# State transposes, first weight split, small loads and first row loads of the compression moved into the prompt scan

**Trace summary.** The page is one execution under the profiler, slowest core; times in us unless marked ns, Lnnn a source line. Parts: engine busy times, 40 slices in busy tenths (PEclk is TensorE's granted clock), DMA queues, the critical chain, the costliest instruction groups (busy, mean ns, idle before and its releaser), DMA issues.

```text
span 3111.8 us, 57668 instructions
## 1 busy us (share of the span) xinstructions
PE 2992.3 (96%) x22398; PEld 2796.7 (90%) x22398; DVE 1101.2 (35%) x1885; ACT 1012.9 (33%) x1979; POOL 1122.0 (36%) x910
## 2 busy tenths in 40 slices
PE   8999999988987889998999999999999999999998
PEld 7999977776955658997999999999999999999998
DVE  3155330027435553126222222222222233434444
ACT  4222322244343663226222222222222223434433
POOL 2444323343010223335434434434434443344333
PEclk9999999998998899998999999999999999999999
DMA  6333343331555004433222222222222222222234
GB/s 189 84 81 81 85 129 91 92 90 39 108 177 109 1 2 135 152 107 106 81 82 83 81 81 84 81 82 84 81 81 84 81 81 81 83 83 81 81 109 143
DMA packets 385851, 285.39 MB, mean 92 GB/s; under 512 B 95603, under 2 KB 322003, under 8 KB 384396
## 3 DMA queue, kind: packets, MB, share of 16 engines
q1 hardware_dynamic: 383620, 279.04, 31.8%
q10 hardware_dynamic: 2112, 4.72, 0.4%
HBM read 259.98 MB, written 31.97 MB: 94 GB/s over the span
## 4 chain that ended last, share of the span: by engine, by line
PE 85%; ACT 4%; DVE 4%; issue 3%; SPq 3%; POOL 1%; DMA 0%; POOLq 0%; DVEq 0%; ACTq 0%; PEldq 0%
PE ps L2375 17%; PE ps L1770 15%; PE ps L1772 15%; PE ps L1771 14%; PE ps L2273 7%; PE ps L1830 3%; PE ps L1831 3%; PE ps L1832 3%; SPq L564 2%; PE ps L2238 1%; PE ps L2204 1%; ACT scores_p L975 1%; ACT pT_prompt L986 1%; PE ps L2128 1%; PE ps L2217 1%
## 5 line engine op out<-in xcount | busy, mean ns | idle before, releaser
L1712 POOL TENSOR_TENSOR w_lo<-w_raw,w_hi 128x512 fp32r<-128x512 f32 x572 | 740.3, 1294 | 1108.1 <-ACT w_hi L1080 626.6
L1770 PE MATMUL ps<-hT_hi,w_hi 128*128 128x288 f32 x3520 | 1048.7, 298 | 1.0 <-DVE hT_lo L1143 0.6
L1771 PE MATMUL ps<-hT_lo,w_hi 128*128 128x288 f32 x3520 | 1041.5, 296 | 0.0
L1772 PE MATMUL ps<-hT_hi,w_lo 128*128 128x288 f32 x3520 | 1037.8, 295 | 0.0
L1772 PEld LDWEIGHTS ps<-hT_hi,w_lo 128*128 128x128 f32 x3520 | 665.9, 189 | 0.0
L1770 PEld LDWEIGHTS ps<-hT_hi,w_hi 128*128 128x128 f32 x3520 | 662.4, 188 | 3.0 <-DVE hT_lo L1143 0.8
L1771 PEld LDWEIGHTS ps<-hT_lo,w_hi 128*128 128x128 f32 x3520 | 664.0, 189 | 0.0
L1080 ACT ACTIVATE w_hi<-w_raw 128x512 fp32r<-128x512 f32 x328 | 208.3, 635 | 813.9 <-PE ps L1772 813.9
L1645 POOL TENSOR_TENSOR w_lo<-w_raw,w_hi 128x512 fp32r<-128x512 f32 x176 | 233.1, 1324 | 416.9 <-ACT w_hi L760 416.9
L760 ACT ACTIVATE w_hi<-w_raw 128x512 fp32r<-128x512 f32 x258 | 162.9, 631 | 611.1 <-PE ps L1772 229.6
L743 DVE TENSOR_TENSOR act_lo<-ffn_act_T,act_hi 128x576 fp32r<-128x576 f32 x172 | 218.2, 1269 | 320.0 <-ACT act_hi L736 319.9
(11 more groups left out here) (385 smaller groups left out, 3615.3 us busy)
## 6 DMA issues: line engine op xcount, KB each, us to landing
w_raw<-in_ffn_w_gate SPq DMA_DIRECT2D x172, 256.0 KB, 2.9
w_raw<-in_ffn_w_up SPq DMA_DIRECT2D x172, 256.0 KB, 2.9
w_raw<-in_ffn_w_down SPq DMA_DIRECT2D x172, 256.0 KB, 3.0
w_raw<-in_w_in SPq DMA_DIRECT2D x144, 256.0 KB, 2.8
w_raw<-in_w_out SPq DMA_DIRECT2D x64, 256.0 KB, 3.2
w_raw<-in_w_in SPq DMA_DIRECT2D x64, 128.0 KB, 2.8
cmp_rows<-in_cache_kv SPq DMA_DIRECT2D x64, 128.0 KB, 3.1
kv_rows<-in_cache_kv SPq DMA_DIRECT2D x32, 256.0 KB
```

Source lines behind the costliest of these rows:

```text
L1712: pool.tensor_tensor(w_lo[:, u % 2, :], w_raw[:, u % 4, :], w_hi[:, u % 2, :].bitcast(F32), ALU.subtract).then_inc(lo_done, 1)
L1770: pe.matmul(o, W[0], X[0], start=(k == 0), stop=False)
L1771: pe.matmul(o, W[0], X[1], start=False, stop=False)
L1772: i = pe.matmul(o, W[1], X[0], start=False, stop=(k == KT - 1))
```

**Old kernel.**

| | us |
|---|---|
| median of 3 runs (lowest to highest) | 3111.39 (3107.76 to 3112.82) |
| profiled execution, its own time | 3113.56 |
| profiled execution, span of the trace | 3111.8 |
| TensorE busy | 2992.3 (96%) |
| VectorE busy | 1101.2 (35%) |
| ScalarE busy | 1012.9 (33%) |
| GpSimd busy | 1122.0 (36%) |

**Reference program.**

```python
def step(h, inp):                      # ssd_scan, one chunk
    xc, ac, bc, cc = inp
    acum = jnp.cumsum(ac, axis=1)
    ...
    y = jnp.einsum('bijg,bijgr,bjgrp->bigrp', cb, decay, xc)
    y = y + jnp.einsum('bign,bgrpn->bigrp', cc, h) * jnp.exp(acum)[..., None]
    h = (h * jnp.exp(acum[:, -1])[..., None, None]
         + jnp.einsum('bjgn,bjgrp->bgrpn', bc, xc * to_end[..., None]))
    return h, y
...
    hid = ... einsum('bnsgd,sdh->bngh', ch[:, 1:] + pe2[1], w12[1]) + b1   # compress
    return jnp.einsum('bngh,hd->bngd', jax.nn.gelu(hid), w2) + b2
...
    kc = compress(kv[:, :, 0], cmp_pe[0], cmp_w1[0], cmp_b1[0], cmp_w2[0], cmp_b2[0], n_cmp)
    vc = compress(kv[:, :, 1], cmp_pe[1], cmp_w1[1], cmp_b1[1], cmp_w2[1], cmp_b2[1], n_cmp)
```

**Modification.**

- The transposes of the state come behind unit 16 of the scan, those of the convolution rows in two halves behind units 17 and 18, each with its copy on VectorE.
- The split of the first weight goes in eight parts: the high parts on ScalarE in units 3 to 10, the low parts on VectorE in units 4 to 11.
- The copies of the B rows go from ScalarE to VectorE.
- The loads of the weight, of the small parameters and of the prompt's rows are issued at the start of the scan; several tiles lie elsewhere for it.
- The one-hot load comes ahead of the third sample's rows, the bias rows behind the first two hidden products; the idle products (keep_busy) between are dropped.

The core of the diff (left out: the other tiles' places, and counts of semaphores that follow from it):

```diff
...
-        cso = at("conv_out", [27, XBC], RA + 30720)
-        hso = at("state_out", [128, 8, 128], RA + 47104)
+        cso = at("conv_out", [27, XBC], RA + 4096)
+        hso = at("state_out", [128, 8, 128], RA)
...
-        oh = at("onehot_sb", [33, BL], RA + 18432)
+        oh = at("onehot_sb", [33, BL], XF + 11520)
...
             sp.dma_start(ngb[:], dram(A["ssm_norm_g"], 0, [[0, 128], [1, 1024]])).then_inc(ld_ssd, 16)
+            for a in range(2):
+                sp.dma_start(w1p[:, a], dram(A["cmp_w1"], a * 262144, [[128, 128], [16384, 16], [1, 128]])).then_inc(ld_w1, 16)
+            sp.dma_start(tab[0:32, :], A["rel_table"]).then_inc(ld_c, 16)
+            sp.dma_start(pes, A["cmp_pe"].rearrange("l a (s q) d -> (l a s) (q d)", q=2)).then_inc(ld_c, 16)
+            sp.dma_start(w2t, dram(A["cmp_w2"], 0, [[64, 128], [8192, 2], [1, 64]])).then_inc(ld_c, 16)
+            sp.dma_start(b1t, dram(A["cmp_b1"], 0, [[1, 128], [128, 2]]), allow_slow_non_contiguous=True).then_inc(ld_c, 16)
+            for a in range(2):
+                sp.dma_start(cs[64 * a:64 * a + 64, 130:131], dram(A["cmp_b2"], 0, [[1, 64], [1, 1]])).then_inc(ld_c, 16)
+            sp.dma_start(b2v, dram(A["cmp_b2"], 64, [[0, NCMP], [1, 64]])).then_inc(ld_c, 16)
+            sp.wait_ge(kv_stored, 64)
...
+            def prompt_rows(p, q):
...
+                src = O["kv_prompt"].rearrange("l b t s g d -> (l b t) (s g) d")[128 * p:128 * p + 128].rearrange("(i q) x d -> i x q d", q=2)[:, 0:8]
+                sp.dma_start(craw[64 * (p % 2):64 * (p % 2) + 64, 0, p // 2][:, :, q, :], src[:, :, q, :]).then_inc(slot_loaded[0], 16)
...
+            for p in range(4):
+                for q in range(2):
+                    prompt_rows(p, q)
...
                              kvt[8 * q:8 * q + 8, 4, 1024:1536]).then_inc(out_stored, 16)
-            for a in range(2):
-                sp.dma_start(w1p[:, a], dram(A["cmp_w1"], a * 262144, [[128, 128], [16384, 16], [1, 128]])).then_inc(ld_w1, 16)
-            sp.wait_ge(fin_copied, 2)
+            sp.wait_ge(fin_copied, 1)
+            sp.dma_start(dram(O["ssm_prompt"], 0, [[STATE, 128], [16384, 8], [1, STATE]]), hso[:]).then_inc(ssd_stored, 16)
+            sp.wait_ge(fin_copied, 3)
...
             sp.dma_start(O["ssm_conv_sample"].rearrange("l b k c -> (l b k) c"), cso[3:27, :]).then_inc(ssd_stored, 16)
-            sp.dma_start(dram(O["ssm_prompt"], 0, [[STATE, 128], [16384, 8], [1, STATE]]), hso[:]).then_inc(ssd_stored, 16)
...
             sp.wait_ge(phase, 12)
-            sp.dma_start(oh[:], A["onehot"]).then_inc(ld_c, 16)
-            sp.dma_start(tab[0:32, :], A["rel_table"]).then_inc(ld_c, 16)
-            sp.dma_start(pes, A["cmp_pe"].rearrange("l a (s q) d -> (l a s) (q d)", q=2)).then_inc(ld_c, 16)
-            sp.dma_start(w2t, dram(A["cmp_w2"], 0, [[64, 128], [8192, 2], [1, 64]])).then_inc(ld_c, 16)
-            sp.dma_start(b1t, dram(A["cmp_b1"], 0, [[1, 128], [128, 2]]), allow_slow_non_contiguous=True).then_inc(ld_c, 16)
-            for a in range(2):
-                sp.dma_start(cs[64 * a:64 * a + 64, 130:131], dram(A["cmp_b2"], 0, [[1, 64], [1, 1]])).then_inc(ld_c, 16)
-            sp.dma_start(b2v, dram(A["cmp_b2"], 64, [[0, NCMP], [1, 64]])).then_inc(ld_c, 16)
-            sp.wait_ge(kv_stored, 64)
+            sp.wait_ge(ld_c, 112)
...
             ckv = A["cache_kv"].rearrange("l n t s g d -> (l n) (t s g d)")
-            sp.wait_ge(ssd_stored, 48)
             for k, s in enumerate(CORD):
+                if k == 0:
+                    continue
                 if k == 3:
+                    sp.dma_start(oh[:], A["onehot"]).then_inc(ld_c, 16)
...
                     dst = craw[64 * (p % 2):64 * (p % 2) + 64, k % 4, p // 2]
-                    if s < 8:
-                        src = ckv[bass.ds(pages[s][p], 1), :].rearrange("n (i q x d) -> (n i) x q d", q=2, x=16, d=HD)[:, 0:8]
-                    else:
-                        src = O["kv_prompt"].rearrange("l b t s g d -> (l b t) (s g) d")[128 * p:128 * p + 128].rearrange("(i q) x d -> i x q d", q=2)[:, 0:8]
+                    src = ckv[bass.ds(pages[s][p], 1), :].rearrange("n (i q x d) -> (n i) x q d", q=2, x=16, d=HD)[:, 0:8]
...
                 act.wait_ge(tokT_ready, G + 1)
-                dst = xsk[0:n, t, 512 * b:512 * b + 512] if b < 2 else Bk[0:n, t, :]
-                act.activation(dst, ps[0:n, G % 6, :], ACT.Copy).then_inc(tokT_evac, 1)
+                if b < 2:
+                    act.activation(xsk[0:n, t, 512 * b:512 * b + 512], ps[0:n, G % 6, :], ACT.Copy).then_inc(tokT_evac, 1)
...
                     decay_weights(w + 2)
+                if w == 3:
+                    act.wait_ge(ld_w1, 32)
+                if 3 <= w < 11:
+                    a, j = (w - 3) // 4, 4 * ((w - 3) % 4)
+                    act.activation(w1h[:, a, j:j + 4], w1p[:, a, j:j + 4], ACT.Copy).then_inc(prep_hi, 1)
...
-            act.wait_ge(ld_w1, 32)
-            for a in range(2):
-                act.activation(w1h[:, a], w1p[:, a], ACT.Copy).then_inc(prep_hi, 1)
...
             act.wait_ge(prep_mm, 1)
-            act.activation(brow[:, 0:512], ps[0:NH, 0, :], ACT.Copy)
-            act.activation(brow[:, 512:BL], ps[0:NH, 1, 0:BL - 512], ACT.Copy).then_inc(rb_ready, 1)
-            act.wait_ge(prep_mm, 2)
...
                 act.activation(gact[:, a, 0:n], ps[:, 2 + a, 0:n], ACT.Gelu_apprx_tanh, bias=hb[:, a:a + 1]).then_inc(gelu_done, 1)
+                if x == 1:
+                    act.wait_ge(prep_mm, 2)
+                    act.activation(brow[:, 0:512], ps[0:NH, 6, :], ACT.Copy)
+                    act.activation(brow[:, 512:BL], ps[0:NH, 7, 0:BL - 512], ACT.Copy).then_inc(rb_ready, 1)
...
             dve.tensor_copy(yoff[:], yos)
+            for t, (t0, n) in enumerate(TILES):
+                dve.wait_ge(tokT_ready, 3 * t + 3)
+                dve.tensor_copy(Bk[0:n, t, :], ps[0:n, (3 * t + 2) % 6, :]).then_inc(cm_ready, 1)
...
                     out_unit(w - 1)
...
-            dve.wait_ge(few_T, 5)
+                if 4 <= w < 12:
+                    a, j = (w - 4) // 4, 4 * ((w - 4) % 4)
+                    dve.wait_ge(prep_hi, w - 3)
+                    dve.tensor_tensor(w1l[:, a, j:j + 4], w1p[:, a, j:j + 4], w1h[:, a, j:j + 4].bitcast(F32), ALU.subtract).then_inc(w1_lo_done, 1)
+                if w == 18:
+                    dve.wait_ge(z_done, 4)
+                    dve.wait_ge(sT_ready, 3)
+                    dve.tensor_copy(hso[:].rearrange("p (a s) n -> p a (s n)", a=2), ps[:, 6:8, :]).then_inc(fin_copied, 1)
+                if w >= 19:
+                    b = 1024 * (w - 19)
+                    dve.wait_ge(z_done, 12)
+                    if w == 19:
+                        dve.wait_ge(sT_ready, 4)
+                    else:
+                        dve.wait_ge(few_T, 5)
+                    dve.tensor_copy(cso[:, b:b + 1024].rearrange("p (b c) -> p b c", b=2), ps[0:27, 6:8, :]).then_inc(fin_copied, 1)
             dve.wait_ge(ss2_ready, 20)
-            dve.tensor_copy(cso[:].rearrange("p (b c) -> p b c", b=4), ps[0:27, 0:4, :]).then_inc(fin_copied, 1)
-            dve.tensor_copy(hso[:].rearrange("p (a s) n -> p a (s n)", a=2), ps[:, 4:6, :]).then_inc(fin_copied, 1)
...
             dve.reciprocal(ss2, ss2).then_inc(inv_ready, 1)
-            for a in range(2):
-                dve.wait_ge(prep_hi, a + 1)
-                dve.tensor_tensor(w1l[:, a], w1p[:, a], w1h[:, a].bitcast(F32), ALU.subtract).then_inc(w1_lo_done, 1)
...
                 t0, n = TILES[t]
-                if G >= 6:
-                    pe.wait_ge(tokT_evac, G - 5)
+                if t >= 2:
+                    if b < 2:
+                        pe.wait_ge(tokT_evac, 2 * (t - 2) + b + 1)
+                    else:
+                        pe.wait_ge(cm_ready, 4 + t - 1)
...
                 i.then_inc(tokT_ready, 1)
-            pe.wait_ge(tokT_evac, 15)
+            pe.wait_ge(tokT_evac, 10)
+            pe.wait_ge(cm_ready, 9)
...
                 ssd_out(w)
-            pe.wait_ge(unit_done, 20)
-            for k in range(XT):
-                pe.transpose(ps[0:27, k // 4, 128 * (k % 4):128 * (k % 4) + 128], cst[:, k, :], ident)
-            for k in range(8):
-                i = pe.transpose(ps[:, 4 + k // 4, 128 * (k % 4):128 * (k % 4) + 128], hst[:, 128 * k:128 * k + 128], ident)
-            i.then_inc(few_T, 1)
+                if w == 16:
+                    pe.wait_ge(unit_done, 16)
+                    for k in range(8):
+                        i = pe.transpose(ps[:, 6 + k // 4, 128 * (k % 4):128 * (k % 4) + 128], hst[:, 128 * k:128 * k + 128], ident)
+                    i.then_inc(sT_ready, 1)
+                if 17 <= w < 19:
+                    pe.wait_ge(fin_copied, w - 16)
+                    for k in range(8):
+                        i = pe.transpose(ps[0:27, 6 + k // 4, 128 * (k % 4):128 * (k % 4) + 128], cst[:, 8 * (w - 17) + k, :], ident)
```

(41 more changed lines are left out.)

**After the run.** New time over old: 1.0052, so slower.

The changed kernel is slower by half a per cent: 3129.06 us median of 13 runs (3118.49 to 3134.90), against 3110.17 us for the kernel before in the same runs; ratio 1.0052, 95% interval 1.0039 to 1.0065, so about 16 us (12 to 20; the two medians lie 18.9 us apart). A hidden product is, in what follows, one of the compression's groups of products with its first weight.

The account below looks back on a forecast made before the run. The prediction took VectorE to bound the prompt scan, and the chain of waits through row issues on one queue to bound the compression. Scan +9 us and -2 us after it made +7 us: 3118 us, range 3108 to 3127.

Parts of the forecast that it names:

- Most of the head start is lost at that wait; a less crowded queue may give 2 us back: Load queue after the scan: row issues start 11 us sooner, mostly lost waiting for the bias store; 2 us gained.
- the -2 us of this step: Stretch after the scan: the less crowded load queue was to give 2 us back, entered as -2 in the sum.
- The first hidden product comes about 8 us after the last copy: Start of the compression: first hidden product about 8 us after the scan's last copy, instead of 18 us.
- The split on VectorE costs 5 to 8 us: Eight scan units: the weight split's subtraction on VectorE, 4.49 us if undisturbed, takes 5 to 8 us beside GpSimd.
- The transposes inside the last units cost 5 us more than they save: Last scan units: three serial steps of transposes and copies hold up the next unit's scores, net cost 5 us.
- 1.5 were forecast: Before the scan: moving five copies of B rows from ScalarE to VectorE starts the scan 1.5 us earlier.
- The sum for the scan, given as +9 us: Scan and its copies: with split, B-row copies and transposes together, they end about 9 us later.
- The other side: Whole kernel: additions fit VectorE's idle 6 us, the tail overlaps, first hidden product 10 us sooner, end near 3101 us.

**Why the prediction was half right.**

The prediction had the direction, and it named the wait in the load queue, but it forecast +7 us, where the change costs about 16 us (3129.06 us measured, ratio to the kernel before 1.0052, 1.0039 to 1.0065); the measured median lies 2 us above its range of 3108 to 3127.

**Main cause.** The rows of the third to the eighth sample wait in the load queue behind the store of the bias rows, and the change puts these bias rows behind the second hidden product (the second group of products with the compression's first weight), which besides runs at half the clock. The third sample's rows go out 37.3 us after the last copy of the scan (799.76 - 762.44) instead of 25.6 (783.52 - 757.95), and TensorE waits 6.5 instead of 0.7 us for rows. With this store alone moved behind the fourth sample's rows the kernel took 3121.3 us instead of 3129.1 (ratio to before 1.0027, 1.0011 to 1.0044), and the rest of the compression, from the end of the first two hidden products on, 75.5 instead of 83.3 us (74.2 before). With the twelve idle products (the dropped calls of keep_busy) alone put back it took 3123.9 us (1.0038, 1.0022 to 1.0053), and that rest stayed at 82.4 us. Each of these two intervals still overlaps that of the changed kernel. With both edits it took 3112.1 us (0.9992, 0.9975 to 1.0009): the loss is gone.

**"Most of the head start is lost at that wait; a less crowded queue may give 2 us back": the step that failed.** The prediction saw the new chain (one-hot load, bias product, second hidden product, store, rows) and priced it as no later than before, counted from the scan's end (25.5 us), and put the stretch behind the scan at 2 us less than before. It did not ask at which clock the hidden products would run once the idle products in front of them were dropped: the first two took 27.2 us, from the first product to the first one of 256 columns (13.7 before), all of it at a granted clock of 0.50. At the 15.1 us that they took at 1.00 the chain would have come out at about 25 us, as priced (an estimate, 37.3 - 27.2 + 15.1). But the idle products that brought this clock back took their own time: with them the first hidden product began 15.7 us after the last copy instead of 7.3, and the third sample's rows went out after 33.5 us (797.70 - 764.16). So the -2 us of this step were +11.8 us (117.9 against 106.1 us from the last copy of the scan to the end of the compression).

**The first hidden product comes about 8 us after the last copy: right.** It came 7.3 us after it (769.75 - 762.44), and at an earlier time than before (769.75 against 776.17 us), though the scan ended later. The head start was real; the clock and the wait for rows took more than it gave.

**The split on VectorE costs 5 to 8 us: too large.** It was 7.2 us of work, more than the 4.49 us before, as forecast. But the step from the gating of unit 3 to that of unit 11, units counted from 0, took 36.4 us in both traces (690.26 to 726.67, and 690.63 to 726.98 before): VectorE's busy time in it rose from 30.9 to 35.0 us, so the additions fell mostly into its idle time. In part this is luck, as the length of this step moves with the granted clock. With the unchanged scan it took 36.35 us at a mean clock of 0.81 (the kernel before) and 33.2 at 0.95 (that without its idle products); with the split 36.4 at 0.91 (the kernel after) and 38.1 at 0.82 (the one with both edits). In the pair at like clocks, 0.81 and 0.82, the split costs 1.8 us, not 5 to 8.

**The transposes inside the last units cost 5 us more than they save: right in mechanism, too large.** The three steps run one after the other as described, and the scan with its copies took 98.4 instead of 92.8 us. The first gating of the scan came 17.3 us after its first transpose instead of 18.1, 0.8 us earlier where 1.5 were forecast. Of the 5.7 us (unrounded) by which the scan is longer, 0.9 arose up to the gating of unit 14, 2.1 from there to that of unit 15, and 2.7 from there to the last copy. The 2.1 us go with the clock: this one step took 5.0 us at 0.50 instead of 2.9 at 1.00, and in the kernel before without idle products, whose scan is unchanged, 5.2 at 0.50. The last stretch, with the steps inside the units, took 17.9 us at 0.50 (three traces) and 16.1 at 0.64 (bias store later); with them behind the last unit 15.2 to 15.8 us at 0.60 to 0.65 (three traces). So at like clocks the steps cost 0.3 to 0.9 us in these traces; whether they also keep the clock down is not shown. Put back behind the last unit (with the store later and the idle products back), the scan fell from 98.2 to 95.9 us, but the clock of that stretch was 0.61 instead of 0.50, and the time did not move beyond its interval (0.9992 both times). The sum for the scan, given as +9 us (its own terms add up to 8.5 to 11.5), was thus +5.7 us in the trace, and about 4 of these go with a lower clock.

**The other side (3101 us, if VectorE's additions fall into its idle time and the tail overlaps)** did not come: the first condition held in the main in this trace, the second did not, and the clock was not among the conditions.

**What to carry to other kernels.**

Before a step is moved, follow what its product releases: here a small store that one in-order load queue waits for was put behind more work, and 6 of 8 samples' rows behind it. A wait in a shared queue belongs right before the first transfer that needs it, or behind those that do not. A start that is earlier on the time axis is worth what the engine's clock makes of it: look at the granted clock of the stretch in which the moved work will run, and count the filler that is dropped along with a wait, but test that by itself: put back, it cost 10.1 us of start here and gave 12.1 us.

**What the runs showed of the hardware.**

The clock did not rise under steady products. In the changed kernel TensorE was busy for 16.00 of 16 us from 776 to 792 us, mostly with products of 160 columns, and the granted clock stayed at 0.50 (1.2 GHz) from 740 to 800 us; the products were 256 columns wide from 797 us on, and from 800 to 804 us the clock was 0.99. With the later store it was the same (0.50 from 750 to 796 us). The Trainium skill, page "TensorE: Matmul & The Clock Gate", section "What you observe", tells that sustained matmul activity brings the full clock; in these two traces that does not hold. But in the kernel before without idle products the same kind of products began at 0.50 at 776.45 us, and the clock was at 1.00 by 780 us; there the trace agrees with the page of the Trainium skill. What tells the two apart no run here shows. It isn't chance of one execution: over the runs the median granted clock of the whole kernel is 0.974 for the changed one (13 runs) and for the one with the later store (12), 0.9785 and 0.9805 with the idle products back (alone, and with the store later), 0.9785 for the kernel before without idle products (10), and 0.980 before (35).

The idle products did lift it in both places: the clock is at 0.94 from 764 to 766 us in the kernel before, 6 us after the first of them, and at 1.00 from 770 us with them put back; in the kernel before without them it stayed at 0.50 until 775. And just behind the store of the bias rows one issue of rows took 5.78 us in the changed kernel and 4.51 us in the kernel before, where most take 0.60.
